# Half-float indices and shares for the dense experts' one-hot steps, made on ScalarE and GpSimd instead of VectorE

## The chip, the cores and the metric

One core of a Trainium2 chip runs the whole program. The metric is the device time of one execution in microseconds; the times of several runs of the kernel before are given below, and one execution was recorded by the profiler. Engines are named as the profile names them: PE is TensorE, DVE is VectorE, ACT is ScalarE, POOL is GpSimd, SP is SyncE.

## The reference, cut to what matters

The kernel computes one layer of a diffusion backbone for 9 tiles of 128 tokens (1 tile of context, 8 of latent tokens): attention and retention, an output projection, and then a retrieval among 16384 single-neuron experts (128 x 128 product keys, 8 heads, 16 experts a head, so 128 pairs of expert and share for each token). Only the last part is touched by the change:

```python
v1, i1 = lax.top_k(s1, PEER_TOPK)
v2, i2 = lax.top_k(s2, PEER_TOPK)
...
top_s, sel = lax.top_k(cand, PEER_TOPK)
eidx = jnp.take_along_axis(cidx, sel, axis=-1)      # i1 * 128 + i2
g = jax.nn.softmax(top_s, axis=-1).astype(xb.dtype)
act = jax.nn.gelu(jnp.einsum('thkd,td->thk', u_table[eidx], xb), approximate=False)
return jnp.einsum('thk,thkd->td', g * act, v_table[eidx])
```

## The kernel before, in words

The program is a row of stages with a barrier of all engines between them. `stage_scores` (L1648) makes the scores of all tiles and sorts them; its result is `keep.pairsT`, three rows for each token as columns: first index, second index and share of the 128 pairs. `stage_experts` (L2252) then does the retrieval. The first three tiles (`SPARSE`) gather their experts' rows; the last six tiles (`DENSE`, 768 tokens) are done densely in two groups of `GROUP` = 3 tiles (384 tokens): for each of the 128 values of the second index a dense product with all 128 experts, weighted by a matrix of shares that is zero where a token did not choose an expert.

These matrices are made by `WeightSteps`, 4 tokens a step, 96 steps a group. In one step VectorE (`vector`, L2214) compares the 128 keys with the token's half-float indices, into `hot_j` (L2221) and `hot_i` (L2222), and multiplies `hot_j` by the two half-float parts of the share, into two `hot_w` (L2225); TensorE (`tensor`, its products at L2234) turns them into 4 matrices with 8 products, alternately into the banks `pw` and `p_a`; ScalarE (`scalar`, its copy at L2242) copies a bank to `wt`. After 4 steps SyncE stores a block of 16 tokens, 1 MB, to DRAM (L2249). VectorE may be two steps ahead of TensorE (`LEAD`), TensorE two banks ahead of ScalarE. The first group's 96 steps stand alone ahead of the main loop; the second group's run inside the first group's main loop.

What VectorE needs for the steps is made at the head of the stage, on VectorE itself (L2626 to L2630): `keep.index` is a half-float copy of the two index rows of all 768 dense tokens, `keep.parts[0]` the shares times 2^14 rounded to half floats, `keep.parts[1]` the half float of what the rounding left out. Then come the keys themselves (L2211) and three small instructions for the sparse tiles (L2633, L2634, L2636) that make `keep.experts` from what TensorE has transposed at L2778. Only then the first step follows.

Beside the first group's steps TensorE makes products of the last experts ahead of time: `down_ahead` (L2792) for the second group's tokens, one sixth of a product after each step from step 6 on. It needs `h_ahead`, the tokens' 1.5 MB, which GpSimd loads as its first work of the stage (L2572), and a 0.5 MB block of the expert table, which SyncE loads (L2409). In the order of TensorE a piece of `down_ahead` stands between two steps, so the steps wait with it.

At the end of `stage_scores` the last tile is sorted by VectorE. GpSimd multiplies one of the two one-hot arrays by the index (L1828), VectorE the other (L2113), then VectorE adds them up (L2117), makes the shares (L2120 to L2122), TensorE transposes them (L1899), ScalarE copies them to `pairsT` (L2002), and the barrier follows. Beside it TensorE and ScalarE make eight earlier products (L1944, L2033).

Of the kernel before, what the change touches and what calls it, by code (L numbers as in the profile page):

```python
# [7 lines left out]
F32R = mybir.dt.float32r  # L8
# [29 lines left out]
GROUP = 3  # L38
SPARSE = 3
# [1608 lines left out]
def stage_scores(nc, sem, m, keep, a):  # L1648
# [58 lines left out]
    waited = sem("sort_waited")  # L1707
    LINKS, LATE, SPLIT = 20, 6, 4
# [12 lines left out]
    with nc.Block() as block:  # L1721
# [41 lines left out]
        def in_turns(eng, columns, scores, before, sort):  # L1763


            before()

            def turn(t, projects=True, transposes=True, sorts=True):
                columns(t, projects, transposes)
                scores(t)  # L1770
                if sorts:
                    sort(t - 1)

            turn(0, sorts=False)
            for t in range(1, READ):
                turn(t)
            with eng.Fori(READ, TILES - 2) as t:
                turn(t)
            turn(TILES - 2, transposes=False)
            turn(TILES - 1, projects=False, transposes=False)  # L1780
            sort(TILES - 1)

        @block.gpsimd
        def _(pool):
# [68 lines left out]
            in_turns(pool, columns, lambda t: None, before, pick)  # L1853

# [102 lines left out]
        def _(act):  # L1957
# [78 lines left out]

            keep_pairs(TILES - 3)
# [214 lines left out]
def stage_experts(nc, sem, m, keep, a):  # L2252
# [11 lines left out]
    v_raw, v_hi, v_lo = two("v_raw", [P, D]), two("v_hi", [P, D], F32R), two("v_lo", [P, D], F32R)  # L2264
# [3 lines left out]
    x1 = [m.sb(f"x1g{i}", [P, D]) for i in range(GROUP)]  # L2268
# [10 lines left out]
    hs = [x1[s][:].rearrange("p (k c) -> p k c", k=KD) for s in range(SPARSE)]  # L2279
    rest_w = w_ring[:].rearrange("p a b j t -> p (a b j t)")[:, 0:DENSE]  # L2280
# [5 lines left out]
    p_idx = [p_y[0][:, 0, 0:DENSE_AT], p_y[0][:, 1, 0:DENSE_AT], p_y[1][:, 0, 0:DENSE_AT]]  # L2286
    p_h = p_y[2][:].rearrange("p b c -> p (b c)")
# [20 lines left out]
    part_done, idx_full, idx_done, cols_turned, cols_read = (sem(x) for x in ("part_done", "idx_full", "idx_done", "cols_turned", "cols_read"))  # L2308
# [38 lines left out]

    def weight_steps(eng, body):
        body(0, 0)
        body(1, 1)  # L2350
        with eng.Fori(1, w.STEPS // 2) as k:
            for s in range(2):
                body(k * 2 + s, s)
# [49 lines left out]
    with nc.Block() as block:  # L2403
# [144 lines left out]
        def _(pool):  # L2548
# [22 lines left out]

            pool.dma_start(h_ahead, keep.h2_dram[:, :, DENSE_AT + GT:DENSE_AT + 2 * GT]).then_inc(h_ahead_in, 16)  # L2572
# [45 lines left out]
        def _(dve):  # L2618
            def link(ins, n):
                ins.then_inc(part_done, 1)  # L2620
                dve.wait_ge(part_done, n)

            dve.sem_inc(g_full, 1)
            shares = keep.pairsT[:, 2, DENSE_AT:T]
            tiles = lambda r: p_idx[r].rearrange("p (s k) -> p s k", s=SPARSE)
# [12 lines left out]
            weight_steps(dve, lambda n, s: w.vector(dve, n, s))  # L2638
# [134 lines left out]
        def _(pe):  # L2773
            pe.sem_inc(w.pw_full, w.LEAD)
            pe.sem_inc(y_step, 1)
            for r in range(3):
                for s in range(SPARSE):
                    last = nc.tensor.transpose(p_idx[r][:, s * P:(s + 1) * P], keep.pairsT[:, r, s * P:(s + 1) * P], keep.ident)  # L2778
            last.then_inc(idx_full, 1)
# [86 lines left out]
def build(nc, a, debug=None):  # L2866
    with ExitStack() as stack:
# [44 lines left out]

        with ExitStack() as s1:
            m1 = Mem(nc, s1)

            keep.mix = m1.sb("mix", [P, TILES, D])
# [35 lines left out]
        keep.h_rows = top.sb("h_rows", [P, SPARSE, D])  # L2952
        keep.index, keep.parts = (top.sb(x, [P, 2, DENSE], F16)[:] for x in ("index", "parts"))
# [44 lines left out]
```

## Time and profile before

| what | value |
|---|---|
| median of 3 runs | 3591.07 us (3589.82, 3591.07 and 3603.67) |
| span of the profiled execution | 3590.2 us; no other time of that execution is listed |
| everything up to the experts' stage | 0 to about 1320 us |
| first group's steps alone | about 1320 to 1483 us, PE busy 147.5 of 163 us, DVE 145.6 us |
| main loop of both groups | 1483 to 3590 us, PE busy 2080.8 of 2107 us, DMA share 0.96 |

All times in the rows are microseconds from the span's start. In a row of the timeline the first number is the start, the second the time until the end of the last of the instructions merged in it, xN their count, and the bracket says how long the engine had been idle before and whose work ended that. Since VectorE starts an instruction before the one ahead of it has fully ended, starts lie closer together than durations say. PEclk in a row of stretches is TensorE's granted clock as a share of full speed, 1.00 for 2.4 GHz and 0.50 for 1.2 GHz.

### The profile page before, as it was taken

To read this page: it belongs to the slowest core of one execution; us is meant where nothing else is said; L and a number is where in the kernel's file an instruction comes from. 1 tells how busy PE (TensorE), PEld (TensorE's weight loads), DVE (VectorE), ACT (ScalarE), POOL (GpSimd) and SP (SyncE) were. 2 spreads that over 40 slices of the span, in tenths; PEclk is the share of its full clock that TensorE was granted. 3 is DMA by queue.
4 is the path that set the end of the run, shared out by engine and by line. 5 is a ranking of instruction groups with operands and counts; after the bars stand their busy time and mean duration, and the time that the engine had idled before them with its cause. 6 is when DMAs were issued, how large, how long until landed. Compare 5 with 4: busy or idle time off the path is not lost.

```text
span 3590.2 us, 54963 instructions
## 1 busy us (share of the span) xinstructions
PE 3432.0 (96%) x18078; PEld 2856.2 (80%) x18078; DVE 2964.7 (83%) x5733; ACT 1390.5 (39%) x2125; POOL 1481.1 (41%) x1122
## 2 busy tenths in 40 slices
PE   7899889988999979999999999999999999999998
PEld 2899769876444446789888899899988999999987
DVE  8455578855788899799999999988888998988987
ACT  7411364462122228444444444433333333333332
POOL 3233020053322210264444444454466776666662
PEclk9999999989999989999999999999999999999999
DMA  8599429956311139999999999999999999999997
GB/s 310 190 361 351 166 81 321 312 215 218 134 35 35 65 106 324 325 351 355 341 357 350 338 354 352 354 353 368 310 348 375 374 367 371 371 355 364 375 364 281
DMA packets 399667, 1047.91 MB, mean 292 GB/s; under 512 B 32107, under 2 KB 185551, under 8 KB 390195
## 3 DMA queue, kind: packets, MB, share of 16 engines
q0 software_dynamic: 134416, 505.99, 39.1%
q1 hardware_dynamic: 213612, 478.03, 36.6%
q10 hardware_dynamic: 51512, 62.42, 5.0%
q8 instruction: 53, 0.87, 0.1%
q14 instruction: 74, 0.60, 0.0%
HBM read 892.52 MB, written 153.80 MB: 291 GB/s over the span
## 4 chain that ended last, share of the span: by engine, by line
PE 53%; DMA 5%; DVE 3%; issue 1%; POOL 1%; ACT 0%; ACTq 0%; DVEq 0%; SPq 0%; POOLq 0%
PE p_y L2835 25%; PE p_a L2821 8%; PE p_a L2818 8%; PE p_a L2817 8%; DMA pairsT<-act_ahead 2%; PE pw L2234 2%; DMA weights_spill<-wt 1%; PE p_y L2792 1%; DMA rows<-in_v,pairsT 1%; DVE rows L2684 1%; DVE h_rows L2696 0%; DMA rows<-u_rows,pairsT 0%; POOL rows L2565 0%; DVE u_lo L2644 0%; PE p_a L2234 0%
## 5 line engine op out<-in xcount | busy, mean ns | idle before, releaser
L2565 POOL DMA_INDIRECT rows<-u_rows,pairsT x384 | 490.8, 1278 | 580.2 <-DVE pairsT L2684 529.3
L2565 POOL DMA_INDIRECT rows<-in_v,pairsT x384 | 588.0, 1531 | 337.4 <-DVE h_rows L2696 251.6
L2817 PE MATMUL p_a<-h_hi,u_hi 128*128 128x384 f32 x1856 | 623.1, 336 | 5.0 <-ACT pairsT L2513 4.2
L2818 PE MATMUL p_a<-h_lo,u_hi 128*128 128x384 f32 x1856 | 626.4, 337 | 0.0
L2696 DVE SCALAR_TENSOR_TENSOR h_rows<-rows,pairsT,h_rows 128x1024 f32<-128x1024 f32 x381 | 476.6, 1279 | 51.4 <-DMA rows<-in_v,pairsT 49.2
L2684 DVE CUSTOM_DVE_ANT_0 rows<-rows,h_rows 128x1024 f32<-128x1024 f32 x384 | 459.1, 1220 | 19.9 <-DMA rows<-u_rows,pairsT 19.5
L2835 PE MATMUL p_y<-v_hi,g_hi 128*128 128x512 f32 x1464 | 465.7, 399 | 2.7 <-ACT g_hi L2519 2.6
L2835 PE MATMUL p_y<-v_lo,g_hi 128*128 128x512 f32 x1464 | 455.1, 392 | 0.0
L2835 PE MATMUL p_y<-v_hi,g_lo 128*128 128x512 f32 x1464 | 371.9, 389 | 3.2 <-DVE g_lo L2678 3.2
L2821 PE MATMUL p_a<-h_hi,u_lo 128*128 128x384 f32 x1856 | 361.3, 335 | 8.5 <-DVE u_lo L2644 8.5
L2817 PEld LDWEIGHTS p_a<-h_hi,u_hi 128*128 128x128 f32 x1856 | 349.3, 188 | 15.5 <-issue 5.4
L2818 PEld LDWEIGHTS p_a<-h_lo,u_hi 128*128 128x128 f32 x1856 | 349.1, 188 | 8.9
L2519 ACT ACTIVATE g_hi<-pairsT 128x384 fp32r<-128x384 f32 x256 | 134.8, 526 | 567.0 <-DVE pairsT L2671 550.2
L2506 ACT ACTIVATE v_hi<-v_raw 128x1024 fp32r<-128x1024 f32 x244 | 257.2, 1054 | 245.1 <-PE p_y L2835 242.9
L2644 DVE TENSOR_TENSOR u_lo<-u_raw,u_hi 128x1024 fp32r<-128x1024 f32 x232 | 283.1, 1221 | 66.5 <-ACT u_hi L2488 64.2
L2821 PEld LDWEIGHTS p_a<-h_hi,u_lo 128*128 128x128 f32 x1856 | 325.9, 188 | 9.7 <-DVE u_lo L2644 9.7
L2835 PEld LDWEIGHTS p_y<-v_lo,g_hi 128*128 128x128 f32 x1464 | 275.4, 188 | 62.7
L2835 PEld LDWEIGHTS p_y<-v_hi,g_lo 128*128 128x128 f32 x1464 | 274.7, 188 | 60.7 <-DVE g_lo L2678 3.7
L2660 DVE TENSOR_TENSOR v_lo<-v_raw,v_hi 128x1024 fp32r<-128x1024 f32 x244 | 297.8, 1221 | 9.7 <-ACT v_hi L2506 6.4
L2835 PEld LDWEIGHTS p_y<-v_hi,g_hi 128*128 128x128 f32 x1464 | 265.7, 188 | 48.2 <-ACT g_hi L2519 5.5
L1891 PE MATMUL psc<-wc,hs 128*128 128x512 f32 x576 | 252.0, 596 | 0.0
L2242 ACT ACTIVATE wt<-pw 128x512 f32 (+1 forms) x144 | 157.3, 1092 | 238.9 <-PE pw L2234 176.6
(379 smaller groups left out, 6012.4 us busy)
## 6 DMA issues: line engine op xcount, KB each, us to landing
v_raw<-in_v SPq DMA_DIRECT2D x244, 512.0 KB
u_raw<-in_uT SPq DMA_DIRECT2D x232, 512.0 KB
w_ring<-weights_spill POOLq DMA_DIRECT2D x31, 1536.0 KB
wada<-in_w_ada SPq DMA_DIRECT2D x48, 512.0 KB, 7.0
u_rows<-pairsT ACTq DMA_DIRECT2D x48, 512.0 KB, 6.7
key_cols<-in_uT SPq DMA_DIRECT2D x48, 512.0 KB, 6.9
u_rows<-key_rows SPq DMA_DIRECT2D x48, 512.0 KB, 5.5
weights_spill<-wt SPq DMA_DIRECT2D x24, 1024.0 KB, 5.2
```

Source lines behind the costliest of these rows:

```text
L1891: last = nc.tensor.matmul(psc[:, 4 * b:4 * b + 4, :], hs[:, k, :], wc[:, k, 4 * b:4 * b + 4, :], start=k == 0, stop=k == KD - 1)
L2242: self.nc.scalar.activation(out.rearrange("p j b -> p b j"), banks[s % len(banks)], ACT.Copy, scale=1.0 / SHARE_UNIT).then_inc(self.pw_rea ...
L2506: nc.scalar.activation(hi, raw, ACT.Copy).then_inc(vhi_full, 1)
L2565: pool.indirect_dma_start(rows[s][n % SLOTS][:], None, (keep.u_rows, v_rows)[g], at).then_inc(rows_in[s][n % SLOTS], 16)
L2644: nc.vector.tensor_sub(u_lo[s][:], u_raw[s][:], u_hi[s][:].bitcast(F32)).then_inc(ulo_full, 1)
L2660: nc.vector.tensor_sub(lo, raw, hi.bitcast(F32)).then_inc(vlo_full, 1)
L2684: nc.vector.tensor_tensor_reduce(out=slot[:], in0=slot[:], in1=keep.h_rows[:, s, :], op0=ALU.mult, op1=ALU.add, scale=1.0, scalar=0.0, acc ...
L2696: nc.vector.scalar_tensor_tensor(out=total, in0=slot[:], scalar=share, in1=total, op0=ALU.mult, op1=ALU.add).then_inc(rows_used, 1)
L2817: nc.tensor.matmul(p_a[:, 0:GT], u_hi[s][:, k, :], h_hi[:, k, :], start=k == 0, stop=False)
L2818: nc.tensor.matmul(p_a[:, 0:GT], u_hi[s][:, k, :], h_lo[:, k, :], start=False, stop=False)
L2821: last = nc.tensor.matmul(p_a[:, 0:GT], u_lo[s][:, k, :], h_hi[:, k, :], start=False, stop=k == KD - 1)
L2835: last = nc.tensor.matmul(p_y[i][:, half, :], part[s][:, i * P:(i + 1) * P], vv[:, half * 512:(half + 1) * 512], start=begin, stop=stop)
```

## The change

The half-float arrays are made elsewhere. For the first group's 384 tokens ScalarE makes `index` and `parts[0]` in the sort's stage, behind the last tile's scores, as soon as the pairs of tiles 3 to 5 are in `pairsT`; GpSimd makes `parts[1]` with two instructions behind its multiplication for the last tile. For the second group's 384 tokens ScalarE makes them at the head of the experts' stage, behind two copies for the sparse tiles which move from VectorE to ScalarE, and GpSimd makes the remainder with two instructions that stand ahead of its load of `h_ahead`. VectorE keeps the keys and the one instruction for `experts`, which now stands behind step 1. To have the arrays alive across both stages, `keep.mix` (the attention's output, 9 rows of 1024) now lives through the program, and `index`, `parts`, `rest`, `h_rows`, `x1` and one of the two `v_raw` buffers are laid into it.

```diff
 stage_scores, GpSimd
             in_turns(pool, columns, lambda t: None, before, pick)
+            pool.wait_ge(upper_full, 1)
+            nc.gpsimd.tensor_scalar(keep.rest, keep.pairsT[:, 2, group], SHARE_UNIT, None, ALU.mult).then_inc(lower_full, 1)
+            pool.wait_ge(lower_full, 1)
+            nc.gpsimd.tensor_sub(keep.parts[:, 1, 0:GT], keep.rest, keep.parts[:, 0, 0:GT]).then_inc(lower_full, 1)
+            pool.wait_ge(lower_full, 2)
 stage_scores, ScalarE
+            act.wait_ge(pairs_read, READ + 2 * GROUP)
+            nc.scalar.activation(keep.index[:, :, 0:GT], keep.pairsT[:, 0:2, group], ACT.Copy)
+            nc.scalar.activation(keep.parts[:, 0, 0:GT], keep.pairsT[:, 2, group], ACT.Copy, scale=SHARE_UNIT).then_inc(upper_full, 1)
             keep_pairs(TILES - 3)
             exps(TILES - 2)
 stage_experts, buffers
-    v_raw, v_hi, v_lo = two("v_raw", [P, D]), two("v_hi", [P, D], F32R), two("v_lo", [P, D], F32R)
+    v_raw, v_hi, v_lo = [m.sb("v_raw0", [P, D])[:], keep.mix[:, 2 * SPARSE - 1]], two("v_hi", [P, D], F32R), two("v_lo", [P, D], F32R)
-    x1 = [m.sb(f"x1g{i}", [P, D]) for i in range(GROUP)]
+    x1 = [keep.mix[:, 2 * SPARSE + i] for i in range(GROUP)]
 stage_experts, ScalarE
             act.sem_inc(w.wt_free, 1)
             act.sem_inc(w.pw_read, w.LEAD)
+            act.wait_ge(idx_full, 1)
+            nc.scalar.activation(keep.dots, tiles(0), ACT.Copy).then_inc(idx_done, 1)
+            nc.scalar.activation(keep.shares, tiles(2), ACT.Copy).then_inc(shares_kept, 1)
+            nc.scalar.activation(keep.parts[:, 0, later], keep.pairsT[:, 2, later_tokens], ACT.Copy, scale=SHARE_UNIT).then_inc(later_upper, 1)
+            nc.scalar.activation(keep.index[:, :, later], keep.pairsT[:, 0:2, later_tokens], ACT.Copy).then_inc(later_upper, 1)
 stage_experts, GpSimd
+            pool.wait_ge(later_upper, 1)
+            nc.gpsimd.tensor_scalar(keep.rest, keep.pairsT[:, 2, later_tokens], SHARE_UNIT, None, ALU.mult).then_inc(later_lower, 1)
+            pool.wait_ge(later_lower, 1)
+            nc.gpsimd.tensor_sub(keep.parts[:, 1, later], keep.rest, keep.parts[:, 0, later]).then_inc(later_lower, 1)
             pool.dma_start(h_ahead, keep.h2_dram[:, :, DENSE_AT + GT:DENSE_AT + 2 * GT]).then_inc(h_ahead_in, 16)
 stage_experts, VectorE
-            nc.vector.tensor_copy(keep.index, keep.pairsT[:, 0:2, DENSE_AT:T])
-            link(nc.vector.tensor_scalar(rest_w, shares, SHARE_UNIT, None, ALU.mult), 1)
-            link(nc.vector.tensor_copy(keep.parts[:, 0, :], rest_w), 2)
-            link(nc.vector.tensor_sub(rest_w, rest_w, keep.parts[:, 0, :]), 3)
-            link(nc.vector.tensor_copy(keep.parts[:, 1, :], rest_w), 4)
             w.keys(dve)
-            dve.wait_ge(idx_full, 1)
-            nc.vector.tensor_copy(keep.shares, tiles(2))
-            nc.vector.tensor_copy(keep.dots, tiles(0)).then_inc(idx_done, 1)
+            w.vector(dve, 0, 0)
+            w.vector(dve, 1, 1)
             dve.wait_ge(idx_done, 1)
             nc.vector.scalar_tensor_tensor(out=keep.experts.bitcast(U32), in0=tiles(1), scalar=float(N_KEYS), in1=keep.dots,
                                            op0=ALU.mult, op1=ALU.add).then_inc(idx_done, 1)
-            weight_steps(dve, lambda n, s: w.vector(dve, n, s))
+            with dve.Fori(1, w.STEPS // 2) as k:
+                for s in range(2):
+                    w.vector(dve, k * 2 + s, s)
+            dve.wait_ge(later_upper, 2)
+            dve.wait_ge(later_lower, 2)
+            dve.wait_ge(shares_kept, 1)
 build
+        keep.mix = top.sb("mix", [P, TILES, D])
+        keep.h_rows = keep.mix[:, 0:SPARSE]
+        halves = keep.mix[:, SPARSE:SPARSE + 2].rearrange("p t c -> p (t c)").bitcast(F16)
+        keep.index, keep.parts = (halves[:, i * 2 * DENSE:(i + 1) * 2 * DENSE].rearrange("p (r t) -> p r t", r=2) for i in range(2))
+        keep.rest = keep.mix[:, SPARSE + 1, D // 2:D // 2 + GROUP * P]
```

The order of VectorE at the head of the experts' stage, before:

```order
L2626 CAST index<-pairsT 128x1536
L2627 TENSOR_SCALAR w_ring<-pairsT 128x768
L2628 CAST parts<-w_ring 128x768
L2629 TENSOR_TENSOR w_ring<-w_ring,parts 128x768
L2630 CAST parts<-w_ring 128x768
L2211 CAST pairsT<-grid 128x256
L2633 COPY pairsT<-p_y 128x384
L2634 COPY pairsT<-p_y 128x384
```

and with the change (its line numbers are the changed kernel's; `mix` now holds the indices and parts):

```order
L2221 CAST pairsT<-grid 128x256
L2231 TENSOR_TENSOR hot_j<-pairsT,mix 128x512
L2232 TENSOR_TENSOR hot_i<-pairsT,mix 128x512
L2235 TENSOR_TENSOR hot_w<-hot_j,mix 128x512 x2
L2231 TENSOR_TENSOR hot_j<-pairsT,mix 128x512
L2232 TENSOR_TENSOR hot_i<-pairsT,mix 128x512
L2235 TENSOR_TENSOR hot_w<-hot_j,mix 128x512 x2
L2639 SCALAR_TENSOR_TENSOR pairsT<-p_y,pairsT 128x384
```

Seven instructions leave VectorE's path to the first step, and the eighth comes behind step 1.

The order of GpSimd from its last multiplication in the sort to its first loads in the experts' stage (the branches and the ISA row between them are the barrier, the ISA row at L1857 is a configuration instruction), with the change:

```order
L1830 TENSOR_TENSOR mix<-mix,step 128x2048
L1857 ISA
L1857 TENSOR_SCALAR mix<-pairsT 128x384
L1859 TENSOR_TENSOR mix<-mix 128x384
L1723 UNCONDITIONAL_BRANCH
L2895 ISA
L2558 UNCONDITIONAL_BRANCH
L2584 TENSOR_SCALAR mix<-pairsT 128x384
L2586 TENSOR_TENSOR mix<-mix 128x384
L2587 DMA w_ring<-h_spill 128x8x384
```

Before, the load of `h_ahead` (the last row) was the first thing behind the barrier, and nothing stood between the multiplication and the barrier.

The order of ScalarE at the head of the experts' stage, with the change; before, its first row was the first copy to `wt`:

```order
L2473 ACTIVATE pairsT<-p_y 128x384
L2474 ACTIVATE pairsT<-p_y 128x384
L2475 ACTIVATE mix<-pairsT 128x384
L2476 ACTIVATE mix<-pairsT 128x2x384
L2252 ACTIVATE wt<-pw 128x4x128
```

Four copies now stand between TensorE's transposes and the first `wt`.

## Rows read from the trace of the kernel before

**Rows 1.** Main loop as one stretch: length, PE, PEld, DVE, ACT, POOL busy, clock, DMA share, GB/s.

```profile
1483.00:3590.00 2107.00, 2080.77 (x10920) 1870.85 (x10920) 1867.73 (x2553) 807.02 (x1069) 1140.26 (x830) 1.00 0.96 353
```

**Rows 2.** Timeline of DVE, end of the sort and head of the experts' stage.

```profile
1308.28 5.80 DVE L2113 TENSOR_TENSOR mix<-mix,idxf 128x2048 f16<-128x2048 f16 x1
1314.19 2.41 DVE L2117 TENSOR_TENSOR mix<-mix 128x2048 f16<-128x2048 f16 x3
...
1320.60 0.96 DVE L2626 CAST index<-pairsT 128x1536 f16<-128x1536 f32 x1 [2.66 <-PEq L2882]
...
1324.62 0.29 DVE L2211 CAST pairsT<-grid 128x256 f16<-128x256 f32 x1
...
1326.01 0.56 DVE L2636 SCALAR_TENSOR_TENSOR pairsT<-p_y,pairsT 128x384 uint32<-128x384 f32 x1
1326.48 0.41 DVE L2221 TENSOR_TENSOR hot_j<-pairsT,index 128x512 f16<-128x512 f16 x1
...
1327.82 0.42 DVE L2221 TENSOR_TENSOR hot_j<-pairsT,index 128x512 f16<-128x512 f16 x1
```

**Rows 3.** Timeline of PE from the last transposes of the sort.

```profile
1318.00 0.90 PE L1899 MATMUL pT<-grid,pairs 128*128 128x128 f32 x3 [5.79 <-DVE pairs L2122]
1320.84 2.15 PE L2778 MATMUL p_y<-grid,pairsT 128*128 128x128 f32 x9 [1.94 <-PEq L2882]
1327.96 1.03 PE L2234 MATMUL pw<-hot_w,hot_i 128*128 128x128 f16 x8 [4.96 <-DVE hot_w L2225]
...
1336.06 1.01 PE L2234 MATMUL pw<-hot_w,hot_i 128*128 128x128 f16 x8 [0.35 <-DVE hot_w L2225]
1336.87 0.95 PE L2792 MATMUL p_y<-w_ring,rows 128*128 128x384 f32 x1
```

**Rows 4.** Timeline of POOL, end of the sort and head of the experts' stage.

```profile
1307.26 4.68 POOL L1828 TENSOR_TENSOR mix<-mix,step 128x2048 f16<-128x2048 f16 x1 [15.72 <-DVE mix L2106]
1320.98 1.07 POOL L2572 DMA_DIRECT2D w_ring<-h_spill  x1 [9.05 <-POOLq L2882]
```

**Rows 5.** Timeline of ACT: a copy of 384 columns, the first copy to wt.

```profile
1318.94 0.49 ACT L2002 ACTIVATE pairsT<-pT 128x384 f32<-128x384 f32 x1 [6.20 <-PE pT L1899]
1329.09 1.06 ACT L2242 ACTIVATE wt<-pw 128x512 f32<-128x512 f32 x1 [9.67 <-PE pw L2234]
```

**Rows 6.** DMA issues by line from 1300 to 1500 us: size, count, microseconds to landing.

```profile
w_ring<-h_spill POOLq DMA_DIRECT2D x1, 1536.0 KB, 8.3
```

**Rows 7.** Stretches of the first group's steps, columns as in the first group.

```profile
1326.00:1328.00 2.00, 0.04 (x1) 0.05 (x2) 1.99 (x6) 0.00 (x0) 0.00 (x0) 0.50 0.99 368
1328.00:1334.00 6.00, 4.76 (x39) 3.71 (x40) 6.00 (x19) 4.06 (x4) 0.00 (x0) 0.50 0.02 7
...
1342.00:1390.00 48.00, 47.50 (x376) 32.50 (x375) 44.55 (x131) 39.22 (x42) 0.00 (x0) 1.00 0.86 296
```

**Rows 8.** Groups of POOL instructions by shape over the whole span: mean ns of one.

```profile
L527 POOL TENSOR_TENSOR w_lo<-w_raw,w_hi 128x640 fp32r<-128x640 f32 x32 | 51.1, 1598 | 2.6
L525 POOL CAST w_hi<-w_raw 128x640 fp32r<-128x640 f32 x32 | 23.1, 723 | 213.5 <-DMA w_raw<-in_w_in 138.5 <-PE pz L650 75.0
L743 POOL TENSOR_TENSOR k_rows<-pairsT,k_rows 128x128 fp32r<-128x128 f32 x20 | 9.2, 478 | 0.8
L739 POOL CAST k_rows<-pairsT 128x128 fp32r<-128x128 f32 x20 | 6.4, 347 | 71.1 <-DVE pairsT L930 71.1
```

**Rows 9.** Timeline of POOL in the first stage, same shapes as in the group above.

```profile
35.08 8.21 POOL L233 CAST w_hi<-w_raw 128x640 fp32r<-128x640 f32 x1 [2.59 <-DMA w_raw<-in_w_in]
...
55.14 9.37 POOL L235 TENSOR_TENSOR w_lo<-w_raw,w_hi 128x640 fp32r<-128x640 f32 x1
```

**Rows 10.** Timeline of DVE beside the third of these.

```profile
55.01 4.61 DVE L315 TENSOR_TENSOR wada_lo<-wada,wada_hi 128x1024 fp32r<-128x1024 f32 x4
...
60.15 2.34 DVE L315 TENSOR_TENSOR wada_lo<-wada,wada_hi 128x1024 fp32r<-128x1024 f32 x2
...
63.12 2.47 DVE L343 TENSOR_TENSOR h_lo<-hT_first,h_hi 128x1024 fp32r<-128x1024 f32 x1
```

More of the change, by code:

```diff
@@ L1707, in stage_scores @@
     waited = sem("sort_waited")
+    group = slice(DENSE_AT, DENSE_AT + GROUP * P)
+    upper_full, lower_full = sem("shares_upper"), sem("shares_lower")
     LINKS, LATE, SPLIT = 20, 6, 4
@@ L2278, in stage_experts @@
     y = [wt_flat[:, i * D:(i + 1) * D] for i in range(GROUP)]
-    hs = [x1[s][:].rearrange("p (k c) -> p k c", k=KD) for s in range(SPARSE)]
-    rest_w = w_ring[:].rearrange("p a b j t -> p (a b j t)")[:, 0:DENSE]
+    hs = [x1[s].rearrange("p (k c) -> p k c", k=KD) for s in range(SPARSE)]
+    later, later_tokens = slice(GT, GROUPS * GT), slice(DENSE_AT + GT, T)
     p_a = m.ps("p_a", [P, 512])
@@ L2286, in stage_experts @@
     p_idx = [p_y[0][:, 0, 0:DENSE_AT], p_y[0][:, 1, 0:DENSE_AT], p_y[1][:, 0, 0:DENSE_AT]]
+    tiles = lambda r: p_idx[r].rearrange("p (s k) -> p s k", s=SPARSE)
+    shares_kept = sem("shares_kept")
     p_h = p_y[2][:].rearrange("p b c -> p (b c)")
@@ L2307, in stage_experts @@
     cols_in = [sem(f"h_cols_in{s}") for s in range(SPARSE)]
-    part_done, idx_full, idx_done, cols_turned, cols_read = (sem(x) for x in ("part_done", "idx_full", "idx_done", "cols_turned", "cols_read"))
+    idx_full, idx_done, cols_turned, cols_read = (sem(x) for x in ("idx_full", "idx_done", "cols_turned", "cols_read"))
+    later_upper, later_lower = sem("later_upper"), sem("later_lower")
     rows_in = [[sem(f"rows_in{s}{i}") for i in range(SLOTS)] for s in range(SPARSE)]
@@ L2346, in parts_after @@
         return min(SPARSE * J, -(-SPARSE * J * passed // total) + SPARSE * ((j >= 4) + (j >= 8)))
[L2348 to L2353, printed above, removed]
     def blocks(eng, g, pre, post, first=lambda: None, between=lambda: None, weights=lambda n, s: None, late=None, rest=lambda n: None, unroll=False, opened=False):
@@ L2618, in _ @@
         def _(dve):
-            def link(ins, n):
-                ins.then_inc(part_done, 1)
-                dve.wait_ge(part_done, n)
             dve.sem_inc(g_full, 1)
-            shares = keep.pairsT[:, 2, DENSE_AT:T]
-            tiles = lambda r: p_idx[r].rearrange("p (s k) -> p s k", s=SPARSE)
-            nc.vector.tensor_copy(keep.index, keep.pairsT[:, 0:2, DENSE_AT:T])
-            link(nc.vector.tensor_scalar(rest_w, shares, SHARE_UNIT, None, ALU.mult), 1)
-            link(nc.vector.tensor_copy(keep.parts[:, 0, :], rest_w), 2)
-            link(nc.vector.tensor_sub(rest_w, rest_w, keep.parts[:, 0, :]), 3)
-            link(nc.vector.tensor_copy(keep.parts[:, 1, :], rest_w), 4)
             w.keys(dve)
-            dve.wait_ge(idx_full, 1)
-            nc.vector.tensor_copy(keep.shares, tiles(2))
-            nc.vector.tensor_copy(keep.dots, tiles(0)).then_inc(idx_done, 1)
+            w.vector(dve, 0, 0)
+            w.vector(dve, 1, 1)
             dve.wait_ge(idx_done, 1)
@@ L2775, in _, with sparse_pairs @@
             pe.sem_inc(y_step, 1)
[L2776 to L2779, printed above, removed]
+            def sparse_pairs():
+                for r in range(3):
+                    for s in range(SPARSE):
+                        last = nc.tensor.transpose(p_idx[r][:, s * P:(s + 1) * P], keep.pairsT[:, r, s * P:(s + 1) * P], keep.ident)
+                last.then_inc(idx_full, 1)
+            sparse_pairs()
             def token_rows(s):
@@ L2801, in _ @@
                     pe.wait_ge(idx_done, 2)
+                    pe.wait_ge(shares_kept, 1)
                 if n >= EVERY:
@@ L2911, in build @@
         keep.ret_in = stack.enter_context(nc.semaphore("ret_in"))
+        keep.mix = top.sb("mix", [P, TILES, D])
[3 more added lines that the diff above has]
+        keep.rest = keep.mix[:, SPARSE + 1, D // 2:D // 2 + GROUP * P]
         with ExitStack() as s1:
             m1 = Mem(nc, s1)
-            keep.mix = m1.sb("mix", [P, TILES, D])
             s4 = stack.enter_context(ExitStack())
@@ L2951, in build @@
                 return
-        keep.h_rows = top.sb("h_rows", [P, SPARSE, D])
-        keep.index, keep.parts = (top.sb(x, [P, 2, DENSE], F16)[:] for x in ("index", "parts"))
         run(stage_experts)
```

## The prediction, made before the changed kernel was run

> **What bounds the kernel now.** I read the stretches first, to see where a microsecond of this change could count. The main loop, 2107 of 3590 us, keeps PE busy for 2080.77 us at a DMA share of 0.96 [rows 1]; the change gives it the same instructions, so I take its length as fixed. What moves is when it starts: the end of the sort, the barrier, and the first group's steps, 1308 to 1483 us. There the timelines tell who is waited for. At the end of the sort it is VectorE: TensorE idles 5.79 us before the last transposes [rows 3] while VectorE multiplies and adds [rows 2]. Behind the barrier TensorE's nine transposes end at 1322.99 and it idles 4.96 us for the first one-hot arrays [rows 3], because VectorE first works from 1320.60 to 1326.48 on casts and copies [rows 2]. That gap is what the change attacks. From 1328 to 1334 VectorE has no free moment (6.00 of 6.00 us), DMA is idle (0.02) and TensorE is at 0.50, 1.2 GHz; from 1342 TensorE is full, 47.50 of 48 us, at 1.00 [rows 7]. Between lies the point that decides: at 1336.87, behind step 6, TensorE makes the first piece of `down_ahead` [rows 3], for which GpSimd's load of `h_ahead`, issued at 1320.98 [rows 4], had landed 8.3 us later [rows 6], at 1329.3. It had 7.5 us to spare.
>
> **VectorE's head.** With the change only the keys, 0.29 us [rows 2], stand ahead of the first step. The first `hot_j` starts at about 1320.93 instead of 1326.48, **5.55 us earlier**. TensorE took step 0 up 1.48 us after its `hot_j` (1326.48 to 1327.96) [rows 2, 3], which gives 1322.41, but its transposes end at 1322.99, so step 0 starts there: 4.97 us earlier than 1327.96. One step takes VectorE 1.34 us (1326.48 to 1327.82) [rows 2]. The `experts` instruction, 0.56 us, comes behind step 1, at about 1323.65, and step 2 starts when TensorE has done step 0, at 1324.1.
>
> **ScalarE's four copies.** A copy of 384 columns takes 0.49 us [rows 5], one of 768 I take at 0.8, between that and the 1.06 of the copy to `wt`. Overlapping a little they run from 1323.0 to about 1324.85; `parts` of the second group is ready at 1324.3. The first copy to `wt` could have started at 1324.1 and starts 0.75 us late. Only two banks exist, so TensorE's step 2 waits until 1325.95, ends at 1327.0, and VectorE may start step 4 only then, about 0.1 us after it has finished step 3 (1326.9). As a copy to `wt` takes 1.06 us and a step 1.34, ScalarE catches up and this costs nothing later. The two copies in the sort (some 1.3 us at 1267) lie in front of an exponential that VectorE needs some 25 us later: nothing.
>
> **GpSimd's two instructions, and the load behind them.** This is the term that I think decides. No row has these shapes, so I interpolate: a one-input pass takes 0.35 us for 128 columns and 0.72 for 640, a two-input pass 0.48 and 1.60 [rows 8]; for 384 columns that makes 0.5 and 1.0 us when nothing disturbs. They may start when ScalarE's `parts` is ready, 1324.4. Undisturbed they end at 1326.0 and the load of `h_ahead` is issued 5.0 us later than before. But GpSimd loses against VectorE. In the first stage the same one-input pass of 640 columns that takes 0.72 us took 8.21, and the two-input pass of 1.60 took 9.37 [rows 8, 9]. In the second case VectorE ran on from 55.01 past 62.4, L315 four times in 4.61 us and twice in 2.34, undisturbed; the pass ended at 64.51, 1.4 us after the start of L343, which in turn took 2.47 us where L315 of the same 1024 columns takes 1.15 [rows 9, 10]. So GpSimd got the memory at a break in VectorE's stream, and then VectorE waited. The steps are such a stream: no free moment from 1328 to 1334 [rows 7].
>
> The Trainium skill, page "SBUF — State Buffer", section "Who interferes with whom", says that a VectorE instruction with two SBUF inputs contends with a GpSimd instruction that reads SBUF, and that the one issued first holds the shared pair for its whole instruction. That the two contend, these rows agree with; that GpSimd waits for one instruction only, the 9.37 us speak against. By the page's rule each half would wait for one VectorE instruction of 0.42 us, which is the first rival below.
>
> I expect that the first half slips in at the break before step 4 (1326.9 to 1327.4) and that the second is held for anything between one instruction and the rest of the stream. The stream stops when TensorE waits at `down_ahead`: step 6 has its `hot_j` at about 1330.1, TensorE does it from 1331.6 to 1332.6, VectorE may go on with steps 7 and 8 and stands still at 1334.2. The load is thus issued between 1328.7 and 1335.3, and lands 8.3 us later [rows 6], between 1337.0 and 1343.6. At the early end it meets the first block's store and the next table block, 1.5 MB issued at about 1330; at the 368 GB/s of [rows 7] that is 4 us, of which half falls on it: 1339. TensorE's first `down_ahead` comes at 1339 to 1343.6 in place of 1336.87: **2.1 to 6.7 us later**, middle 4.4. All that follows in TensorE's order shifts with it, as it is full from there [rows 7] and stores and loads hang on its steps.
>
> **The tail of the sort.** GpSimd's other two instructions come right behind its multiplication, which ends at 1311.94 [rows 4], in the middle of VectorE's last work. The two do block each other there: VectorE's L2113 lasted 5.80 us, from 1308.28 to 1314.08 [rows 2], of which 3.66 lie beside GpSimd's multiplication. VectorE's sums behind it wait for one another, so there are breaks, and GpSimd's 0.5 and 1.0 us go in. Less what the breaks give, VectorE ends **1.2 us later**; the bounds are 0, if GpSimd waits until VectorE is done (it has 7 us until the barrier, which also covers the configuration row), and 1.7. This shifts everything behind.
>
> **The sum**, against the profiled execution: +1.2 for the tail, +4.4 for the load, between +3.3 and +7.9; 3590.2 becomes 3595.8. The median of the runs shown, 3591.07, stands 0.9 above that execution's span; from it the forecast is **3596.7 us**. The waits at the end of the steps cost nothing (both halves are done 100 us before), nor do the buffers in `mix`: same sizes, same transfers.
>
> **The rivals.** *Short hold:* each half waits for one VectorE instruction. The load goes out at 1326.9 and lands at about 1335.2, TensorE waits 1.7 us less than before, and with the tail it is -0.5: 3590.6 us. For it: VectorE's semaphore waits give breaks. Against: nine-microsecond passes [rows 9]. *The gain comes through:* the one that ends on the other side. If the load lands before TensorE reaches it (1332.1 in an undisturbed row of steps), the 4.97 us of the first step stay, less 1.2: -3.8, 3587.3 us. It decides whether the load lands within 6.1 us of an undisturbed issue at 1326.0: the 8.3 us of [rows 6] speak against, that 1.5 MB at 368 GB/s [rows 7] are only 4.3 us speaks for. *Both halves held:* the first half too misses its break and waits until 1334.2; landing 1344.2, tail 1.7, together +9.0: 3600.1 us. *Nothing:* the stretch to 1483 is bound by DMA at its end and swallows the shift: 3591 us. Against: TensorE is full from 1342 to 1390 and DMA is not, 0.86 [rows 7].
>
> **How the numbers follow.** Forecast 0.60, short hold 0.15, gain 0.10, both held 0.10, nothing 0.05. The range goes from the gain, 3587, to both held with 2 us for the scatter of runs, 3602; it takes in nearly all cases, since their prices come from far rows. A measurement of this kernel can tell about 0.5%, 18 us, from no change; every case lies within. Faster by more 0.02, slower by more 0.04 (a median that falls on an execution like the one of 3603.67), the rest 0.94.
>
> **What would show it.** Right: the first `hot_j` within 0.4 us of the barrier's end; POOL's second half (L2586) several times its 1.0 us; the `h_ahead` load issued at 1329 or later on this clock; TensorE idle for 5 to 11 us behind step 6, released by that load; L2117 to L2122 about a microsecond later behind GpSimd's last multiplication. Wrong: a load issued before 1328, or no idle time of TensorE in front of L2792's first product.

## The result, and the profile after

The median of 22 runs of the changed kernel is 3600.35 us (3594.59 to 3608.37), that of 22 runs of the kernel before beside it 3592.74 us (3583.46 to 3603.67). The ratio over all these runs is 1.0017 (95% interval 1.0010 to 1.0023): the change costs 6.1 us, between 3.6 and 8.3. The two medians alone lie 7.6 us apart, inside that interval. The forecast was +5.6 us, from 3591.07 to 3596.7, with a range of 3587 to 3602. The profiled execution of the changed kernel took 3600.05 us, its span is 3598.3 us.

Single executions differ by a few us in stretches that the change does not touch; this one reached the end of the sort 2.4 us earlier than the execution of [rows 2]. So below, times that are called "behind the head" count from VectorE's first instruction of the experts' stage: 1320.60 before [rows 2], 1318.88 after.

VectorE of the changed kernel, end of the sort and head of the experts' stage (start, duration, then engine, line, tiles):

```profile
1305.83 5.81 DVE L2123 TENSOR_TENSOR mix<-mix,idxf 128x2048 f16<-128x2048 f16 x1
1311.75 3.11 DVE L2127 TENSOR_TENSOR mix<-mix 128x2048 f16<-128x2048 f16 x3
...
1318.88 0.29 DVE L2221 CAST pairsT<-grid 128x256 f16<-128x256 f32 x1 [2.68 <-PEq L2896]
1319.20 0.42 DVE L2231 TENSOR_TENSOR hot_j<-pairsT,mix 128x512 f16<-128x512 f16 x1
...
1324.37 0.76 DVE L2235 TENSOR_TENSOR hot_w<-hot_j,mix 128x512 f16<-128x512 f16 x2
1325.54 0.43 DVE L2231 TENSOR_TENSOR hot_j<-pairsT,mix 128x512 f16<-128x512 f16 x1 [0.41 <-PE pw L2244]
1325.88 0.42 DVE L2232 TENSOR_TENSOR hot_i<-pairsT,mix 128x512 f16<-128x512 f16 x1
1326.21 1.47 DVE L2235 TENSOR_TENSOR hot_w<-hot_j,mix 128x512 f16<-128x512 f16 x2
```

The first `hot_j` comes 0.32 us behind the head, where it came 5.88 behind it [rows 2]: the 5.56 us are there. GpSimd in the same place:

```profile
1304.81 4.68 POOL L1830 TENSOR_TENSOR mix<-mix,step 128x2048 f16<-128x2048 f16 x1 [15.76 <-DVE mix L2116]
1309.55 3.12 POOL L1857 TENSOR_SCALAR mix<-pairsT 128x384 f32<-128x384 f32 x1
1312.76 1.09 POOL L1859 TENSOR_TENSOR mix<-mix 128x384 f16<-128x384 f32 x1
1322.64 3.51 POOL L2584 TENSOR_SCALAR mix<-pairsT 128x384 f32<-128x384 f32 x1 [8.80 <-ACT mix L2475]
1326.23 1.17 POOL L2586 TENSOR_TENSOR mix<-mix 128x384 f16<-128x384 f32 x1
1327.35 0.98 POOL L2587 DMA_DIRECT2D w_ring<-h_spill  x1
```

In place of 0.4 us behind the head [rows 4] the load of `h_ahead` is issued 8.47 behind it. For the first 3.76 us of these GpSimd waits for ScalarE's copy (L2475); the other 4.7 are its two instructions. 0.1 and 0.5 us after the issue SyncE issues the first block's store and the next table block, on a timeline of its queue:

```profile
1327.43 0.33 SPq L2259 DMA_DIRECT2D weights_spill<-wt  x1
1327.81 0.43 SPq L2415 DMA_DIRECT2D rows<-in_uT  x1
```

What TensorE makes of it, from the last transposes of the sort to where it is full:

```profile
1316.25 0.90 PE L1906 MATMUL pT<-grid,pairs 128*128 128x128 f32 x3 [6.63 <-DVE pairs L2132]
...
1321.03 1.06 PE L2244 MATMUL pw<-hot_w,hot_i 128*128 128x128 f16 x8
...
1324.36 1.01 PE L2244 MATMUL pw<-hot_w,hot_i 128*128 128x128 f16 x8 [1.29 <-ACT wt L2252]
...
1330.78 1.01 PE L2244 MATMUL pw<-hot_w,hot_i 128*128 128x128 f16 x8 [0.66 <-DVE hot_w L2235]
1339.09 1.65 PE L2805 MATMUL p_y<-w_ring,rows 128*128 128x384 f32 x2 [7.30 <-DMA w_ring<-h_spill]
1340.53 1.06 PE L2244 MATMUL p_a<-hot_w,hot_i 128*128 128x128 f16 x8
1341.39 1.59 PE L2805 MATMUL p_y<-w_ring,rows 128*128 128x384 f32 x2
1342.77 1.06 PE L2244 MATMUL pw<-hot_w,hot_i 128*128 128x128 f16 x8
1343.63 1.81 PE L2805 MATMUL p_y<-w_ring,rows 128*128 128x384 f32 x4
1345.28 0.62 PE L2244 MATMUL p_a<-hot_w,hot_i 128*128 128x128 f16 x8
```

ScalarE's copies begin 2.40 us behind the head, and the first copy to `wt` stands behind the four:

```profile
1321.28 0.49 ACT L2473 ACTIVATE pairsT<-p_y 128x384 f32<-128x384 f32 x1 [3.60 <-PE p_y L2788]
...
1322.45 0.84 ACT L2476 ACTIVATE mix<-pairsT 128x768 f16<-128x768 f32 x1
1323.18 1.04 ACT L2252 ACTIVATE wt<-pw 128x512 f32<-128x512 f32 x1
```

The gain can be followed until it is gone. Step 0 comes 2.15 us behind the head instead of 7.36 [rows 3], 5.21 earlier. Step 6 comes 11.90 behind it instead of 15.46 [rows 3], still 3.56 earlier. Then TensorE stands still for 7.30 us, released by the load, and the first `down_ahead` comes 20.21 behind the head instead of 16.27 [rows 3], **3.94 us later**. The main loop's first product starts 161.5 behind the head, at 1480.4, instead of 154.9, at 1475.5: 6.6 later ([rows 1] count the loop from 1483 on). Its row, before and after:

```profile
1475.54 0.44 PE L2817 MATMUL p_a<-h_hi,u_hi 128*128 128x384 f32 x1 [0.58 <-ACT pairsT L2477]
1480.42 0.45 PE L2831 MATMUL p_a<-h_hi,u_hi 128*128 128x384 f32 x1 [0.58 <-ACT pairsT L2488]
```

The waits from 1318 to 1500 us in the changed kernel (sum, count, longest) show who stood behind that load: VectorE, two steps ahead and not allowed further, waited 8.4 us for TensorE's step:

```profile
DVE hot_j L2231 <- PE p_a L2244: 11.0, 8, 8.4
```

Behind the standstill this execution loses a little more, and why is open. These are the stretches from the head to the first `down_ahead`, and the same 5.91 us behind it (busy times with counts of PE, PEld, DVE, ACT, POOL, then granted clock, DMA share, GB/s); first the kernel before:

```profile
1320.60:1336.87 16.27, 9.17 (x66) 7.25 (x66) 16.06 (x40) 6.36 (x6) 1.07 (x1) 0.50 0.49 177
1336.87:1342.78 5.91, 5.91 (x35) 3.88 (x34) 4.65 (x14) 3.18 (x3) 0.00 (x0) 0.73 0.71 247
```

and the changed one:

```profile
1318.88:1339.09 20.21, 8.97 (x66) 7.34 (x66) 13.82 (x38) 8.94 (x11) 5.60 (x3) 0.50 0.52 182
1339.09:1345.00 5.91, 5.91 (x24) 3.82 (x25) 2.44 (x7) 2.11 (x2) 0.00 (x0) 0.56 0.27 111
```

TensorE is at 1.2 GHz (0.50) up to here in both. Behind it the mean granted clock is 0.56 in the changed kernel and 0.73 in the kernel before, so 2.4 GHz came later here: TensorE does 24 matmuls in this time instead of 35. The same eight pieces of `down_ahead` and two steps take it 6.19 us (1339.09 to 1345.28, above) and took 5.23 before, from 1336.87 to the last of these rows of the kernel before:

```profile
1340.30 0.62 PE L2234 MATMUL pw<-hot_w,hot_i 128*128 128x128 f16 x8
...
1342.10 0.62 PE L2234 MATMUL p_a<-hot_w,hot_i 128*128 128x128 f16 x8
```

That is **0.96 us** more. It is not shown that the standstill causes it. Executions without any standstill differ by more: run 2 below, which changes nothing for TensorE, took 4.27 us for the same work (1345.08 to 1349.35), and run 8 took 5.91:

```profile
1331.52 1.59 PE L2807 MATMUL p_y<-w_ring,rows 128*128 128x384 f32 x2
...
1337.43 0.62 PE L2245 MATMUL p_a<-hot_w,hot_i 128*128 128x128 f16 x8
```

In this pair of executions the tail of the sort (0.69, below) and the load (3.94) make 4.6 of the 7.3 us by which the main loop starts later (0.69 and 6.6). The other 2.7, these 0.96 among them, are no larger than what executions without a standstill differ by, as shown further down.

### The profile page after: what moved, and what is told of

It is laid out like the page before. It is cut to its first block, busy times and chain, and to the rows that moved or that the text cites. A ratio compares the mean times of both kernels' runs of the same rounds, so it can differ in the third digit from the quotient of the medians.

```text
span 3598.3 us, 54972 instructions
## 1 busy us (share of the span) xinstructions
PE 3431.0 (95%) x18078; PEld 2856.8 (79%) x18078; DVE 2962.4 (82%) x5726; ACT 1392.9 (39%) x2131; POOL 1499.1 (42%) x1126
## 4 chain that ended last, share of the span: by engine, by line
PE 56%; DMA 4%; DVE 2%; POOL 1%; issue 1%; ACT 0%; ACTq 0%; SPq 0%; DVEq 0%; POOLq 0%
PE p_y L2849 27%; PE p_a L2832 8%; PE p_a L2835 8%; PE p_a L2831 8%; PE pw L2244 1%; DMA weights_spill<-wt 1%; PE p_y L2805 1%; DMA rows<-in_v,pairsT 1%; POOL rows L2576 1%; DVE rows L2692 1%; DMA rows<-u_rows,pairsT 0%; DMA w_ring<-h_spill 0%; PE p_a L2244 0%; DVE u_lo L2652 0%; DMA act_ahead<-pairsT 0%
## 5 line engine op out<-in xcount | busy, mean ns | idle before, releaser
L2576 POOL DMA_INDIRECT rows<-in_v,pairsT x384 | 596.2, 1553 | 329.8 <-DVE mix L2704 246.8
L2704 DVE SCALAR_TENSOR_TENSOR mix<-rows,pairsT,mix 128x1024 f32<-128x1024 f32 x381 | 476.8, 1280 | 60.1 <-DMA rows<-in_v,pairsT 60.1
L2692 DVE CUSTOM_DVE_ANT_0 rows<-rows,mix 128x1024 f32<-128x1024 f32 x384 | 459.3, 1219 | 19.7 <-DMA rows<-u_rows,pairsT 19.6
L2835 PE MATMUL p_a<-h_hi,u_lo 128*128 128x384 f32 x1856 | 361.8, 336 | 10.4 <-DVE u_lo L2652 10.3
L2499 ACT ACTIVATE u_hi<-u_raw 128x1024 fp32r<-128x1024 f32 x232 | 245.2, 1057 | 0.3 <-DMA u_raw<-in_uT 0.3
L2524 ACT ACTIVATE pairsT<-p_a 128x384 f32<-128x384 f32 x232 | 113.3, 488 | 271.2 <-PE p_a L2835 263.6
```

The source lines that it names most:

```text
L2499: nc.scalar.activation(u_hi[s][:], u_raw[s][:], ACT.Copy).then_inc(uhi_full, 1)
L2576: pool.indirect_dma_start(rows[s][n % SLOTS][:], None, (keep.u_rows, v_rows)[g], at).then_inc(rows_in[s][n % SLOTS], 16)
L2692: nc.vector.tensor_tensor_reduce(out=slot[:], in0=slot[:], in1=keep.h_rows[:, s, :], op0=ALU.mult, op1=ALU.add, scale=1.0, scalar=0.0, acc ...
L2704: nc.vector.scalar_tensor_tensor(out=total, in0=slot[:], scalar=share, in1=total, op0=ALU.mult, op1=ALU.add).then_inc(rows_used, 1)
L2835: last = nc.tensor.matmul(p_a[:, 0:GT], u_lo[s][:, k, :], h_hi[:, k, :], start=False, stop=k == KD - 1)
```

## The experiments

The theory (A): GpSimd's two instructions in front of the load of `h_ahead` make it late, it lands among other transfers, and TensorE stands still for it; everything behind shifts. The rivals: (B) the buffers moved into `keep.mix` make other work slower; (C) the later stages swallow a late start, and the cost comes from elsewhere; and for the size, that the tail of the sort or the sharing of DMA carries most of it. The first four kernels ran on one chip beside 35 runs of the kernel before (median 3594.56 us), the next two beside another series (3593.72), the last two beside a third (3594.65).

**1. The load first.** The changed kernel, only with the load of `h_ahead` in front of GpSimd's two instructions:

```diff
+            pool.dma_start(h_ahead, ...).then_inc(h_ahead_in, 16)
             pool.wait_ge(later_upper, 1)
             nc.gpsimd.tensor_scalar(keep.rest, ...)
             pool.wait_ge(later_lower, 1)
             nc.gpsimd.tensor_sub(keep.parts[:, 1, later], ...)
-            pool.dma_start(h_ahead, ...).then_inc(h_ahead_in, 16)
```

> The changed kernel with GpSimd's load of h_ahead put ahead of its two share instructions in the experts' stage, nothing else. If the late load is the cause of the loss (theory A): the load is issued within 0.6 us of the barrier, TensorE's first down_ahead comes 3 to 5 us earlier against the barrier's end than in the kernel before (12 to 13 us behind VectorE's first instruction, where before it was 16.3 and with the change 20.2), and the time falls 6 to 9 us below the changed kernel's, to 1 to 4 us below the kernel before. If the new places of the buffers cost the time (theory B): the first down_ahead comes as early, but the time stays within 3 us of the changed kernel's. If the end of the steps is bound by DMA and swallows shifts (theory C): the time is that of the kernel before, within 1 us, and TensorE's last down_ahead ends as late after the barrier as before (about 154 us).

Measured: 3591.42 us, ratio to before 0.9988 (0.9979 to 0.9998). GpSimd's timeline at the head of the stage, with VectorE's first instruction at 1322.55:

```profile
1322.94 0.98 POOL L2583 DMA_DIRECT2D w_ring<-h_spill  x1 [5.43 <-POOLq L2896]
1326.33 3.49 POOL L2585 TENSOR_SCALAR mix<-pairsT 128x384 f32<-128x384 f32 x1 [2.40 <-ACT mix L2475]
1329.90 1.17 POOL L2587 TENSOR_TENSOR mix<-mix 128x384 f16<-128x384 f32 x1
```

and TensorE's:

```profile
1334.45 1.01 PE L2244 MATMUL pw<-hot_w,hot_i 128*128 128x128 f16 x8 [0.66 <-DVE hot_w L2235]
1335.26 1.59 PE L2805 MATMUL p_y<-w_ring,rows 128*128 128x384 f32 x2
```

GpSimd's two instructions take as long as in the changed kernel, but nobody waits for them: `down_ahead` follows step 6 with no idle time, 12.71 us behind the head, 3.56 earlier than before, and the main loop starts 149.8 behind it, 5.1 earlier. What was 6.1 us slower is 4.3 us faster (0.7 to 7.5) by the place of one line. (A) holds.

**2. The layout alone.** The kernel before, only with the buffers as the change lays them out:

```diff
-    v_raw, v_hi, v_lo = two("v_raw", [P, D]), ...
+    v_raw, v_hi, v_lo = [m.sb("v_raw0", [P, D])[:], keep.mix[:, 2 * SPARSE - 1]], ...
-    x1 = [m.sb(f"x1g{i}", [P, D]) for i in range(GROUP)]
+    x1 = [keep.mix[:, 2 * SPARSE + i] for i in range(GROUP)]
...
+        keep.mix = top.sb("mix", [P, TILES, D])
+        keep.h_rows = keep.mix[:, 0:SPARSE]
```

> The kernel before with the changed kernel's places of buffers alone (the attention's output lives through the program, and index, parts, h_rows, x1 and one v_raw lie in it); every instruction stays on its engine and in its order. Theory A: the time of the kernel before within 0.1%, and the main loop as long as before. Theory B: 5 to 8 us slower, spread over the main loop.

Measured: 3593.93 us, ratio 0.9993 (0.9985 to 1.0002); `down_ahead` 16.28 behind the head, the main loop 155.0, as before. (B) is out.

**3. The late load alone.** The kernel before, its load of `h_ahead` held until VectorE has made four steps:

```diff
+            pool.wait_ge(w.hot_full, 4)
             pool.dma_start(h_ahead, ...).then_inc(h_ahead_in, 16)
```

> The kernel before with one wait more: GpSimd issues the load of h_ahead only when VectorE has done the one-hot arrays of 4 steps, at about 11.3 us behind VectorE's first instruction of the stage instead of 0.4. Theory A: it lands 8 to 11 us later, TensorE's first down_ahead comes 3 to 6 us later than before, and the program gets slower by 3 to 7 us though nothing else has changed. Theory C: TensorE waits as long there, but the program is within 1.5 us of the kernel before. Theory B says nothing here, the time is then that of theory A or C.

Measured: 3600.17 us, ratio 1.0017 (1.0008 to 1.0026), the same as the whole change. GpSimd's timeline, then TensorE's; VectorE's first instruction is at 1322.13:

```profile
1333.41 0.94 POOL L2573 DMA_DIRECT2D w_ring<-h_spill  x1 [19.95 <-DVE hot_w L2225]
```

```profile
1337.22 1.01 PE L2234 MATMUL pw<-hot_w,hot_i 128*128 128x128 f16 x8 [0.35 <-DVE hot_w L2225]
1343.49 1.65 PE L2793 MATMUL p_y<-w_ring,rows 128*128 128x384 f32 x2 [5.26 <-DMA w_ring<-h_spill]
```

The first `down_ahead` is 21.36 behind the head, 5.09 later than before, the main loop 161.2, 6.2 later, and the total 6.1 us more. So a late `h_ahead` alone is enough for the loss, and what comes behind does not swallow it: (C) is out, with run 1 from the other side.

**4. The tail of the sort as well.** Run 1, and the first group's two GpSimd instructions moved from behind the last multiplication to where GpSimd waits in the last tile's sort:

```diff
 pick, GpSimd, in the last tile only, ahead of the wait for idxf
+                    pool.wait_ge(upper_full, 1)
+                    nc.gpsimd.tensor_scalar(keep.rest, keep.pairsT[:, 2, group], ...)
+                    pool.wait_ge(lower_full, 1)
+                    nc.gpsimd.tensor_sub(keep.parts[:, 1, 0:GT], ...)
 behind the last multiplication
-            pool.wait_ge(upper_full, 1)
-            nc.gpsimd.tensor_scalar(keep.rest, keep.pairsT[:, 2, group], ...)
-            pool.wait_ge(lower_full, 1)
-            nc.gpsimd.tensor_sub(keep.parts[:, 1, 0:GT], ...)
```

> As e1, and GpSimd's first two share instructions go ahead of its last multiplication in the sort (where it waits idle for VectorE) instead of behind it. Theory A with the tail as I priced it: VectorE's sums in the last tile (L2117 to L2122 of the kernel before) take 3.8 us again and not 4.4, so the time is 0.5 to 1 us below that of e1. If GpSimd's halves also disturb VectorE's sort in their new place, that is lost again: the sort's end against the last tile's scores is as late as in e1.

Measured: 3592.95 us, ratio 0.9988 (0.9979 to 0.9997). GpSimd's timeline in the last sort:

```profile
1279.06 1.18 POOL L1822 TENSOR_SCALAR mix<-pairsT 128x384 f32<-128x384 f32 x1
1280.33 0.91 POOL L1824 TENSOR_TENSOR mix<-mix 128x384 f16<-128x384 f32 x1
```

VectorE's sums in that sort:

```profile
1316.98 2.41 DVE L2128 TENSOR_TENSOR mix<-mix 128x2048 f16<-128x2048 f16 x3
```

Undisturbed the two instructions take 1.18 and 0.91 us, and VectorE's sums are back at the 2.41 of [rows 2], from 3.11. The tail is paid by these instructions, then, 0.70 us. The total does not show those 0.7 us against run 1: the intervals are wider than that.

**5. The copies for the second group later.** Run 4, with ScalarE's two copies for the second group behind its copy of step 8, so that the first copy to `wt` no longer stands behind them:

```diff
-            nc.scalar.activation(keep.parts[:, 0, later], ...).then_inc(later_upper, 1)
-            nc.scalar.activation(keep.index[:, :, later], ...).then_inc(later_upper, 1)
 in ScalarE's loop over the steps
+                if n == 8:
+                    nc.scalar.activation(keep.parts[:, 0, later], ...).then_inc(later_upper, 1)
+                    nc.scalar.activation(keep.index[:, :, later], ...).then_inc(later_upper, 1)
```

> As e4, and ScalarE makes the second group's index and upper shares behind its copy of step 8 instead of ahead of its first copy. In e4 TensorE waits 1.30 us for ScalarE before step 2 and 1.49 us for VectorE before step 4. If ScalarE's copies and, through the break they make, GpSimd's first half are what these waits come from, both go: TensorE's first down_ahead comes 10.8 to 11.8 us behind VectorE's first instruction of the stage (12.57 in e4, 16.27 before), and the time falls 0.5 to 2 us below e4's, 3 to 5 us below the kernel before. If VectorE alone sets the pace of these steps, the first down_ahead stays at 12.5 and the time at e4's.

Measured: 3591.85 us, ratio 0.9993 (0.9980 to 1.0005). The first `down_ahead` comes 11.34 behind the head, 1.2 earlier than in run 4: 0.5 of it are there at step 2, which the copies no longer hold, the rest at step 4, which GpSimd's pair no longer meets. But the total gained nothing that shows.

**6. The transfers beside the load.** The changed kernel, with SyncE's first store held until `h_ahead` has landed; the table block behind it waits too:

```diff
         eng.sem_inc(self.wt_free, 1)
+        if held:
+            eng.wait_ge(*held)
...
-                            w.store(sp, b, w.stored)
+                            w.store(sp, b, w.stored, held=(h_ahead_in, 16) if b == 0 else None)
```

> The changed kernel with SyncE holding back the first block's store and the next table block until the load of h_ahead has landed, nothing else. In the changed kernel the load landed 11.7 us after its issue and in the kernel before 8.3. If the store and the table block, issued in the same half microsecond, share the DMA engines with it, it lands 7 to 9 us after its issue, and TensorE's first down_ahead comes 3 to 4 us earlier, 16.5 to 17.5 us behind VectorE's first instruction (20.2 with the change); the time falls 1 to 4 us, unless the store that is now late makes ScalarE wait for a free half of wt, which would show there as a wait of 3 us or more and give it back. If the load is slow for another reason, it still takes 11 to 12 us and nothing changes.

Measured: 3595.72 us, ratio 1.0007 (0.9995 to 1.0019). GpSimd, SyncE's queue and TensorE, each from its timeline; VectorE's first instruction is at 1329.29:

```profile
1333.06 3.51 POOL L2586 TENSOR_SCALAR mix<-pairsT 128x384 f32<-128x384 f32 x1 [8.79 <-ACT mix L2477]
1336.65 1.18 POOL L2588 TENSOR_TENSOR mix<-mix 128x384 f16<-128x384 f32 x1
1337.77 0.98 POOL L2589 DMA_DIRECT2D w_ring<-h_spill  x1
```

```profile
1345.38 0.33 SPq L2261 DMA_DIRECT2D weights_spill<-wt  x1
```

```profile
1345.41 1.65 PE L2807 MATMUL p_y<-w_ring,rows 128*128 128x384 f32 x2 [3.35 <-DMA w_ring<-h_spill]
```

The load is issued 8.48 us behind the head, as in the changed kernel (8.47), beside the same steps of VectorE, and TensorE starts 7.64 us later instead of 11.74. So 4.1 us of the lateness are DMA that the load shared with 1.5 MB of other transfers, and not VectorE's hold on GpSimd, which is the same in both. With them gone `down_ahead` comes 16.12 behind the head and the main loop 155.3, both as before. The total says less: its interval holds no loss at all as well as the whole 1.0017 of the changed kernel.

**7 and 8. Runs 4 and 5 again**, side by side on one chip, to see whether either beats the kernel before by more than chance.

> The kernel e4 once more, on one chip with e8, since e4 and e5 were timed on different chips. Expected: 1 to 5 us below the kernel before, ratio 0.9986 to 0.9997; the first down_ahead 12.6 us behind VectorE's first instruction.

> The kernel e5 once more, beside e7. If the 1.2 us by which its first down_ahead comes earlier (11.3 us behind VectorE's first instruction against 12.6) reach the end, its median is 0.5 to 2 us below e7's. If the end of the steps is set by the DMA queues, both medians are within 1 us of each other, both below the kernel before.

Measured: 3589.46 us, ratio 0.9991 (0.9981 to 1.0002) for run 4's kernel, and 3593.78 us, ratio 1.0000 (0.9988 to 1.0012) for run 5's. The first `down_ahead` came 12.6 and 11.5 us behind the head. Run 4's kernel was below the kernel before twice, by some 3 to 4 us, the second time with an interval that goes just beyond 1. By its ratio it was the lower of the two both times, but the intervals of the two overlap, so that it is the better one is not shown. Run 5's earlier start is not kept, and why was not found: its main loop starts 150.3 and 152.3 behind the head, run 4's at 153.2 and 153.5, and the totals stand the other way round. Neither of the two outcomes that were expected for run 8 came.

## Why the prediction was right, and where it was not

**The point that decides.** The prediction put it at the load of `h_ahead` in front of the first `down_ahead`; runs 1 and 3 show it, from both sides. The 5.55 us on VectorE were right (5.56), and it was right too that none of them arrive. What became of the 7.5 us that the load had to spare can now be told: step 6 came 3.6 us earlier, the issue 8.1 us later, the landing took 3.4 us longer, 7.6 us too much; TensorE stood still for 7.30.

**VectorE and ScalarE.** Step 0 was predicted 4.97 us earlier and came 5.21 earlier: it starts before the transposes have fully ended. The four copies run where they were put, and step 2 on TensorE, predicted 5.35 us behind the head, came at 5.48, released by `wt`. What was wrong is what this costs: VectorE's break before step 4 was predicted at 0.1 us and is 0.41, and step 6 comes 11.90 behind the head where it was to come at 11.0 (1331.6). Some 0.7 of these 0.9 us are the `hot_w` pair that took 1.47 us in place of 0.75. In run 1, where nothing waits for the load, step 6 comes at 11.90 too and `down_ahead` at 12.71, where the rival had reckoned with 11.5 (1332.1, which does not fit the prediction's own step 6, 1331.6 to 1332.6, either); in run 5, without the two copies and with GpSimd's pair later, at 11.34.

**GpSimd's two instructions.** The first half slipped in at the break before step 4, as predicted: it stands from 3.76 us behind the head and ends 7.27 behind it, 1.0 us after VectorE's break began. But its undisturbed time is 1.18 us (run 4), not 0.5. **The step that failed is the second half**, "held for anything between one instruction and the rest of the stream": it took 1.17 us, 0.26 more than undisturbed, though VectorE had been running again since 1325.54, and VectorE's `hot_w` pair waited 0.72 us instead. The sign "several times its 1.0 us" did not come. The two first-stage passes that this step was taken from were the long ones of their lines: the four passes of each averaged 3.65 and 3.88 us, not 8.21 and 9.37. By that step the load was to be issued 8.1 to 14.7 us behind the head, middle 11.4; it was issued at 8.47, near the early end. That the middle of the sum was right all the same is luck, because a second size was off the other way: from issue to TensorE's start it took 11.7 us, where I had taken the 8.3 of [rows 6], and 10.3 at the early end with half of the transfers beside it. Run 6 gives 7.6 with none beside it. Issue 3 us earlier than the middle, landing 3.4 us slower: the forecast of 4.4 us for `down_ahead` met a measured 3.94. The absolute time, 3600.35, lies 3.7 us above the forecast's 3596.7; 1.7 of these are the kernel before, whose median of 22 runs is that much above the median of 3 that the forecast started from.

The Trainium skill, page "SBUF — State Buffer", section "Who interferes with whom", has the one issued first hold the shared pair for its whole instruction. The second half and the `hot_w` pair behind it agree. The first half does not: begun at 1322.64, it ended 1.0 us after the last of seven more VectorE instructions, and its twins in runs 1, 4 and 6 took as long (3.49, 3.50 and 3.51 us). Nor does its end: VectorE's `hot_j` and `hot_i` from 1325.54 on took their usual 0.43 and 0.42 us beside it.

**The tail of the sort** was predicted at 1.2 us, between 0 and 1.7; the sums took 3.11 us in place of 2.41, and from VectorE's last compare to its last product it is 0.69 longer. The one-input pass, 3.12 us long, ended 1.0 us after L2123 (1311.64) and the two-input pass 1.2 us later, both beside the sums.

**All that follows shifts with it** was right in kind. Between the first `down_ahead` and the main loop another 2.7 us came up in this pair of executions. The prediction had nothing for this stretch, and the runs do not show that it belongs to the change: in the seven executions without a standstill it took 137.1 (run 1) to 141.0 us (run 7), 138.7 in the kernel before, 141.3 in the changed one and 139.8 in run 3. The 0.96 us with TensorE's clock are a part of it. For that work run 3 took 5.94 us behind a standstill of 5.26, barely more than run 8 without one (5.91).

**The rivals.** *Short hold* was to issue the load 6.3 us behind the head, *both halves held* at 13.6 (1334.2): neither. *The gain comes through*, priced at -3.8 us if the load is not late, is what run 1 made of the change: -4.3 us (-7.5 to -0.7). *Nothing* fell with run 3.

## What to carry to other kernels

Look at what a moved instruction pushes back on its new engine, a DMA issue above all: here a load of 1.5 MB stood behind two small instructions that first waited 3.8 us for another engine's copies and then took 4.8 us instead of 2.1, and so came into the company of other transfers. An engine that is idle for most of the stretch may still be the one that has to issue something first: put the issue ahead of the work. And the time that a load has to spare shrinks by whatever the work ahead of its use gets shorter, so count what is left of it before counting the gain.

## What the runs showed of the hardware

- GpSimd's one-input pass of 384 float columns took 1.18 us, more than the two-input one of the same columns, 0.91 (run 4); a cast of 640 columns had taken 0.72 [rows 8]. I had worked out 0.5 from the casts: another operation, another price.
- VectorE's instructions without a break between them kept GpSimd's one-input pass waiting: it took 3.51 us in place of 1.18 and ended 1.0 us after VectorE's break of 0.41 us had begun. In the last sort (3.12 us) it ended as long after L2123, and in run 5, where a break of 0.19 us came just behind its start, it took 1.23. The two-input pass behind it was not kept waiting so: it started beside a running VectorE and took 1.17 us (0.97 in run 5), and each time VectorE's `hot_w` pair took 1.47 us in place of 0.75. What decides which of the two engines waits is not shown. VectorE's break in run 5:

```profile
1345.02 0.45 DVE L2232 TENSOR_TENSOR hot_j<-pairsT,mix 128x512 f16<-128x512 f16 x1 [0.19 <-PE p_a L2245]
1345.40 0.41 DVE L2233 TENSOR_TENSOR hot_i<-pairsT,mix 128x512 f16<-128x512 f16 x1
1345.73 1.47 DVE L2236 TENSOR_TENSOR hot_w<-hot_j,mix 128x512 f16<-128x512 f16 x2
```

- TensorE's clock, at 1.2 GHz from the head to the first `down_ahead` both before and with the change, rose some time into this work: the first step of 0.62 us came 6.19 us into it behind a standstill of 7.30 us (1345.28), and 3.43 us into it in the kernel before (1340.30), but 5.91 us into it in run 8 without a standstill either. One pair of executions does not give the price of a standstill.
